# Moved steps, stacked forget weights and seven unsplit weight tiles in a hybrid decoder step

## The chip, the cores and the metric

One Trainium2 chip, two dies of four cores each. The program runs on all eight cores at once, and none talks to another. The time is the device time of the slowest core, in microseconds (us). Engines: TensorE (PE, with PEld its weight loads), VectorE (DVE), ScalarE (ACT), GpSimd (POOL), and SyncE (SP), which only issues transfers.

## The reference

One step of a one-layer decoder, for 512 prompt tokens and 8 sample tokens.

```python
h = rmsnorm(x, g_pre)
qa, ka, va, fa, za, qb, kb, vb, zb, ga, gb = jnp.split(h @ w_in, cuts, axis=-1)
logf = jax.nn.log_sigmoid(fa + b_f)
o_a, o_b, state = attend(...)      # A: 8 heads, logits += C[t] - C[s], C = cumsum(logf); B: dilated, 3 groups x 4 heads
u_a = (o_a * jax.nn.silu(za)) @ w_br_a
u_b = (o_b * jax.nn.silu(zb)) @ w_br_b
merged = jax.nn.sigmoid(ga) * u_a + jax.nn.sigmoid(gb) * u_b
x = x + rmsnorm(merged @ w_out, g_post)
x = x + jax.nn.sigmoid(x @ w_ple_gate) * rmsnorm(p_i @ w_ple, g_ple)
```

## The kernel before

Each core owns 64 prompt tokens and one sample token (66 columns with a copy, `OWN`). It computes keys and values of all 514 columns (`NT`) and everything else for its own 66. All arithmetic is fp32. The weights stream from HBM as 76 tiles of 128 x 1024 fp32 (512 KB), in the order of `SCHED`. Every tile is used in a **split product**: ACT writes `w_hi`, the tile rounded to fp32r (`hi_part`, L939), DVE writes `w_lo = w_raw - w_hi` (`lo_part`, L1118), and PE multiplies hi x hi, hi x lo and lo x hi of both operands (`product`, L584). A wide tile (512 output columns, 66 tokens) takes 6 matmuls of 512 columns. A narrow tile (128 channels as the stationary operand) takes 48 of 256 or 258, or 24 where one half of the tokens is enough.

Each engine walks `SCHED` in order. A step's name says what it is: `KA2` and `VA2` are keys and values of head pair 2 of mixer A, `QA`, `QB`, `QZ`, `zA`, `KO` and `G0` to `G3` are wide tiles (four each; the G are the gates), `vt*` are transposes of values, `sA*`, `pA*` and `oA*` scores, transposed probabilities and outputs of a pair, the same with B for mixer B (`sB0`, `pB0`, ...), `srow`, `sprob`, `sval` and `ssum` are the sample token's attention, `br*`, `out*`, `ple` and `fin*` the tail's products. "Tile 43" below is the tile of that number from 0, here G1's fourth.

What orders the work:
- **Load ring.** SP issues the tile loads in order. Tile n goes into the buffer of the tile nine before it (five at first), once that tile's `w_lo` is done.
- **Split ring.** Four, later six, pairs of `w_hi` and `w_lo`. A tile is converted some 3 to 5 tiles ahead, when the tile that had its pair is multiplied.
- **PSUM.** Four banks for products (jobs), two (`tr`) for transposes and small products (turns), taken in turn. A turn starts on PE when the turn two before it has been read out.
- **Engines are in order.** A conversion that stands ahead of a softmax step on ACT or DVE is done first.
- The forget chain (`forget`, `forget_log`, `forget_sums`) runs on 8 partitions of DVE, and ends in `negC`, which `sA0` needs.
- At the start, column chunk c of `x` (`xT`, 257 KB each, 8 of them) is converted by ACT and DVE (L947, L1143). PE then takes the forget columns of `w_in` (6 small matmuls a chunk) and tile 0 (6 more). Six plain fp32 matmuls ahead of it (`start_clock`) keep PE busy.

Of the kernel before, what the change touches and what calls it, by code (L numbers as in the profile page):

```python
# [136 lines left out]
def split_at(n, engine):  # L137

    if n >= TILE0["ple"] - 1 and n < TILE0["fin0"]:
        return [n + 5] if n < TILE0["ple"] or (engine == "ACT" and n == TILE0["ple"]) else []  # L140
    ahead = lambda t: min(TILES - 1, t + (5 if t >= SPLIT.wider - 3 else 3))
    start = ahead(n - 1) + 1 if n else FIRST
    if n == TILE0["fin0"]:
        start = TILE0["ple"] + (6 if engine == "ACT" else 5)
    return list(range(start, ahead(n) + 1))


POOL_LO = []
# [72 lines left out]
def build(nc, A, O):  # L221
    with ExitStack() as ctx:
# [155 lines left out]
        lo_done, cv, cp = {}, 0, 0  # L378
        for n in range(TILES):
            if n in POOL_LO:  # L380
                cp += 1
                lo_done[n] = (S["lo_p"], cp)
            else:
                cv += 1
                lo_done[n] = (S["lo_v"], cv)
# [93 lines left out]
        def _(pool):  # L479
            own = Tally(s_p, pool)  # L480
            G = nc.gpsimd
            pool.dma_start(pt_i[:, :], A["pages"].to_broadcast([P, PAGES])).then_inc(S["pt"], 16)
# [47 lines left out]
            for s in SCHED:  # L530
                for i in range(TILES_OF[s]):
                    for n in split_at(TILE0[s] + i, "POOL"):
                        if n in POOL_LO:
                            lo_part(n)
# [1031 lines left out]
```

## Time and profile before

| | us |
|---|---|
| median of three runs (lowest to highest) | 258.68 (258.1 to 260.96) |
| the profiled execution | 256.79 |
| its span, slowest core (core 4) | 254.5 |
| spans of the eight cores | 249.2 to 254.5 |
| PE busy, DVE busy, ACT busy | 235.3, 165.6, 129.9 |

The span runs from the first to the last instruction of a core; the other 2.3 us of the execution lie around it. A matmul's busy time in the page overlaps that of the next one, so that the rate of a stretch is read from its first and last start. The chain of waits goes back from the last instruction over whatever released each step.

### The profile page before, as it was taken

What the parts mean: (1) busy time and instruction counts of PE and PEld (TensorE: products, weight loads), DVE (VectorE), ACT (ScalarE), POOL (GpSimd) and SP (SyncE); (2) the same over time, 40 slices, a digit from 0 to 9 for tenths busy, and PEclk for the clock granted to TensorE, in tenths of its full rate; (3) what the DMA queues carried; (4) which work ended last, traced back from release to release, by engine and by line L of the source; (5) the groups of instructions that cost most, each with busy time, mean ns of one, the idle gap of its engine ahead of it and who ended that gap; (6) DMA issues with size and microseconds to landing.
All of it is one profiled execution on the core that took longest, in us unless ns stands there. A gap on an engine that the chain in (4) does not pass through costs nothing.

```text
span 254.5 us, 3755 instructions; the slowest of 8 cores (249.2 to 254.5 us)
## 1 busy us (share of the span) xinstructions
PE 235.3 (92%) x1418; PEld 177.4 (70%) x1418; DVE 165.6 (65%) x297; ACT 129.9 (51%) x196; POOL 37.1 (15%) x51
## 2 busy tenths in 40 slices
PE   7499999989999999989999999997979998798794
PEld 6289958945976879676969969974664554454474
DVE  1394897997434804750384868449970689859793
ACT  3586278408234512742371267535736096396651
POOL 3100359300000008575000000000000030000000
PEclk9869999989999999999998998899997998798799
DMA  7898839999902943998999959945570229999001
GB/s 89 237 249 306 230 109 332 160 234 267 328 37 85 270 145 107 337 202 149 250 177 321 332 167 281 324 162 165 183 282 30 85 62 279 332 343 251 10 0 43
DMA packets 17285, 50.59 MB, mean 199 GB/s; under 512 B 4673, under 2 KB 4933, under 8 KB 17124
## 3 DMA queue, kind: packets, MB, share of 16 engines
q1 hardware_dynamic: 14852, 43.12, 56.1%
q0 software_dynamic: 2128, 7.20, 13.3%
q8 instruction: 11, 0.18, 0.3%
q10 hardware_dynamic: 288, 0.04, 0.1%
q14 instruction: 6, 0.05, 0.1%
HBM read 49.38 MB, written 3.32 MB: 207 GB/s over the span
## 4 chain that ended last, share of the span: by engine, by line
PE 69%; DVE 19%; ACT 4%; issue 4%; DMA 3%; SPq 0%; DVEq 0%; ACTq 0%
PE pj L584 53%; DVE w_lo L1118 10%; DMA xT<-in_xT 3%; ACT w_hi L939 2%; PE tr L812 2%; PE tr L920 2%; PE sc L773 2%; PE sc L772 1%; PE pj L605 1%; PE tr L761 1%; PE tr L749 1%; PE tr L793 1%; DVE probT L1266 1%; PE tr L597 1%; PE sc L783 1%
## 5 line engine op out<-in xcount | busy, mean ns | idle before, releaser
L1118 DVE TENSOR_TENSOR w_lo<-w_raw,w_hi 128x1024 fp32r<-128x1024 f32 x75 | 89.8, 1226 | 27.0 <-ACT w_hi L939 26.8
L939 ACT ACTIVATE w_hi<-w_raw 128x1024 fp32r<-128x1024 f32 x75 | 76.6, 1050 | 26.3 <-PE pj L584 24.3
L584 PE MATMUL pj<-h_hi,w_hi 128*128 128x258 f32 (+1 forms) x224 | 66.0, 295 | 0.1
L584 PE MATMUL pj<-h_hi,w_lo 128*128 128x258 f32 (+1 forms) x224 | 64.6, 289 | 0.0
L584 PE MATMUL pj<-h_lo,w_hi 128*128 128x258 f32 (+1 forms) x224 | 64.4, 287 | 0.0
L584 PEld LDWEIGHTS pj<-h_hi,w_hi 128*128 128x128 f32 x224 | 43.9, 196 | 3.3 <-issue 1.5
L584 PEld LDWEIGHTS pj<-h_lo,w_hi 128*128 128x128 f32 x224 | 44.1, 197 | 0.0
L584 PEld LDWEIGHTS pj<-h_hi,w_lo 128*128 128x128 f32 x224 | 44.0, 196 | 0.0
L584 PE MATMUL pj<-w_hi,h_hi 128*66 128x512 f32 x72 | 29.6, 412 | 0.2 <-DVE w_lo L1118 0.2
L584 PE MATMUL pj<-w_lo,h_hi 128*66 128x512 f32 x72 | 28.9, 402 | 0.0
L584 PE MATMUL pj<-w_hi,h_lo 128*66 128x512 f32 x72 | 28.9, 401 | 0.0
L584 PE MATMUL pj<-w_hi,m_hi 128*66 128x512 f32 (+1 forms) x40 | 15.3, 384 | 2.6 <-DVE st_a L1308 2.1
L1010 ACT ACTIVATE prob<-prob,neg_max 128x512 f32<-128x512 f32 (+1 forms) x6 | 4.7, 778 | 24.1 <-DVE neg_max L1235 15.4
L584 PEld LDWEIGHTS pj<-w_hi,h_hi 128*66 128x66 f32 x72 | 10.1, 140 | 8.7 <-issue 1.4
L584 PE MATMUL pj<-w_hi,m_lo 128*66 128x512 f32 (+1 forms) x40 | 15.5, 386 | 0.0
L584 PE MATMUL pj<-w_lo,m_hi 128*66 128x512 f32 (+1 forms) x40 | 15.1, 379 | 0.0
L584 PEld LDWEIGHTS pj<-w_hi,h_lo 128*66 128x66 f32 x72 | 10.1, 140 | 7.2 <-issue 0.6
L584 PEld LDWEIGHTS pj<-w_lo,h_hi 128*66 128x66 f32 x72 | 10.1, 141 | 5.9 <-issue 0.4
L540 POOL DMA_DIRECT2D x_own<-in_xo x1 | 0.6, 601 | 86.1 <-PE pj L584 86.1
L1078 ACT ACTIVATE oT<-tr 64x64 f32<-64x64 f32 x6 | 1.3, 218 | 19.6 <-PE tr L812 13.2
L1143 DVE SCALAR_TENSOR_TENSOR h_lo<-xT,g_pre,h_hi 128x514 fp32r<-128x514 f32 x8 | 6.0, 752 | 7.8 <-ACT h_hi L947 7.8
L584 PEld LDWEIGHTS pj<-w_hi,m_hi 128*66 128x66 f32 x40 | 6.1, 151 | 5.7 <-issue 4.1
(298 smaller groups left out, 329.6 us busy)
## 6 DMA issues: line engine op xcount, KB each, us to landing
w_raw<-in_w SPq DMA_DIRECT2D x75, 512.0 KB, 6.4
xT<-in_xT SPq DMA_DIRECT2D x8, 257.0 KB, 8.6
out_buf<-in_buf POOLq DMA_DIRECT2D x6, 256.0 KB, 11.5
out_buf<-in_buf POOLq DMA_DIRECT2D x3, 254.0 KB, 9.2
toep<-gen_dram POOLq DMA_DIRECT2D x4, 176.0 KB, 9.7
w_raw<-in_w SPq DMA_DIRECT2D x2, 256.0 KB, 7.3
kv_buf<-in_buf POOLq DMA_DIRECT2D x2, 256.0 KB, 6.5
x_own<-in_xo POOLq DMA_DIRECT2D x1, 264.0 KB, 6.1
```

Of the source, the lines that this page charges most:

```text
L584: ins = mm(out, lhs[a], rhs[b], start=first and i == 0, stop=last and i == 2)
L597: return mm(out, col.to_broadcast([P, P]), ident, start=True, stop=True)
L605: mm(open_job(s)[0:BH, 0:c1 - c0], relb[:, g * BH:(g + 1) * BH], tables[:, c0:c1], start=True, stop=True).then_inc(S["job"], 1)
L749: ins = nc.tensor.transpose(b[:, k * OWN:(k + 1) * OWN], src, ident[0:OWN, 0:OWN])
L761: ins = nc.tensor.transpose(b[:, k * P:(k + 1) * P], v[:, LEAD_IN + k * P:LEAD_IN + (k + 1) * P], ident)
L773: mm(b[:, :], sel(p, AH), negC[:, :], start=False, stop=True).then_inc(S["score"], 1)
L812: ins = mm(b[:, 0:P], v[:, p, k, :], probT[u % 2][:, k, :], start=k == 0, stop=u < AP_ and k == KB - 1)
L920: ins = mm(b[0:AH, 0:AW], prob_s[:, p * AH:(p + 1) * AH], kv_past[:, p, AW:2 * AW], start=p == 0, stop=p == PAGES - 1)
L939: af(hi_of(n)[:, :], raw(n)[:, :], ACT.Copy).then_inc(S["hi"], 1)
L1010: af(prob[u % 2][:, 0:w], prob[u % 2][:, 0:w], ACT.Exp, bias=nm, scale=-1.0, accum_out=den[:, 0, u % 2:u % 2 + 1]).then_inc(S["ex"], 1)
L1118: V.tensor_tensor(lo_of(n)[:, :], raw(n)[:, :], hi_of(n)[:, :].bitcast(F32), ALU.subtract).then_inc(S["lo_v"], 1)
L1143: V.scalar_tensor_tensor(h_lo[:, c, :], xT[:, c, :], g_pre[:, c:c + 1], h_hi[:, c, :].bitcast(F32), ALU.mult, ALU.subtract).then_inc(S["hl ...
```

## The change

- The steps stand in another order (`ORDER`, with a wide step cut in pieces by `:n`). `sA0` comes after QB instead of before it, `srow` before G1 instead of after `sB1`, and `pB0`, `sB1`, `oB0`, `sprob`, `pB1`, `svalA`, `oB1` and `svalB` stand between single tiles of G1 to G3. `ssum` and DVE's `gated` move a tile or two in G3.
- The forget chain's sums are cut in two: `fsA` after KA1 and `fsB` after VA1. Before, both stood after QA's last tile.
- Seven tiles (`WHOLE`: 43, 46, 49, 52, 66, 67 and 68) aren't converted. PE multiplies them in plain fp32, two matmuls of 512 columns in place of six (`whole`), with `h_own`, `og`, `pT` or `x_first` as the other operand. POOL writes `h_own`, 528 elements a partition. Their load buffers come free when PE has used them.
- Forget weights hi and lo stand side by side in one stationary operand of 40 columns. A chunk takes 4 small matmuls for 6; ACT copies two more pieces, and POOL adds the halves.
- POOL's four short loads (`pt_i`, `relb`, `bf`, `self_bias`) wait for tile 0's `w_hi`; `tables` for the forget sum.
- PE gets 3 plain fp32 matmuls of 256 columns after chunk 0 and 4 ahead of `tx0`, whose results are not used.
- The last sigmoids of the gates G2 and G3 are taken out of PSUM directly.

```diff
-SCHED = ["f", "ms", "KA0", "rs", "VA0", "QA", "gen0", "KA1", "vtA0", "tQA", "VA1", "sA0", "QB", ...
+ORDER = ["f", "ms", "KA0", "rs", "VA0", "QA", "gen0", "KA1", "fsA", "vtA0", "tQA", "VA1", "fsB", "QB", "gen1", "vtA1", "sA0", "KA2", "pA0", "VA2", "oA0", "sA1", "gen2", "QZ",
...
+         "oA3", "G0", "later", "KB1", "VB1", "KO", "KN0", "KN1", "tKO", "vtB", "VN0", "VN1", "sB0", "vtN", "srow", "G1:2", "pB0", "sB1", "G1:2",
+         "oB0", "sprob", "G2:1", "pB1", "G2:1", "svalA", "G2:1", "oB1", "G2:1", "svalB", "G3:1", "ssum", "G3:3", "br0", "br1", "tm0", "out0", "tm1", "out1", "ple",
...
+WHOLE = [TILE0[s] + i for s, i in (("G1", 3), ("G2", 2), ("G3", 1), ("br0", 0), ("ple", 0), ("ple", 1), ("fin0", 0))]
+SPLIT = Ring(4, 2, TILE0["VN1"], WHOLE)
...
-SOFTMAX = {"QB": 0, "QZ": 1, "zA": 2, "G0": 3, "G1": 4, "G2": 5}
+SOFTMAX = {"KA2": 0, "QZ": 1, "VA3": 2, "KB0": 3, "G1": 4}
...
                 if RAW.before[n] is not None:
-                    sp.wait_ge(*lo_done[RAW.before[n]])
+                    last = RAW.before[n]
+                    sp.wait_ge(*(tile_done if last in WHOLE else lo_done)[last])
...
+            G.memset(qA[:, :, :, :], 0.0)
+            G.memset(qB[:, :, :, :], 0.0).then_inc(S["zero"], 1)
+            pool.wait_ge(S["hi"], 1)
             pool.dma_start(pt_i[:, :], A["pages"].to_broadcast([P, PAGES])).then_inc(S["pt"], 16)
...
-            pool.wait_ge(S["started"], 1)
+            for job in JOBS_OF["f"]:
+                emptied(pool, job)
+            pool.wait_ge(S["fx"], 2)
+            G.tensor_tensor(fx[:, :], fx[:, :], fe[:, :], ALU.add).then_inc(S["fsum"], 1)
             pool.dma_start(tables[:, :], A["tables"]).then_inc(S["table"], 16)
...
+            def whole(out, x, n, k, first, last):
+                return mm(out, x, raw(n)[:, k * GRP:(k + 1) * GRP], start=first, stop=last)
+
+            def ready(n):
+                pe.wait_ge(*((s_w[RAW.slot[n]], 16 * RAW.use[n]) if n in WHOLE else lo_done[n]))
...
+            def keep_running(count):
+                pe.wait_ge(s_scf[SCORE["B1"] % 2], SCORE["B1"] // 2 + 1)
+                for i in range(count):
+                    mm(sc[0][:, 0:GRP // 2], ident, const[:, 0:GRP // 2], start=True, stop=True)
...
+                        if k < 2:
+                            both = wf[:, c, :, :].rearrange("p a b -> p (a b)")
+                            if c:
+                                mm(b[0:AH, 0:hi - lo], wf[:, c, 0, :], h_lo[:, c, lo:hi], start=False, stop=False)
+                            ins = mm(b[0:5 * AH, 0:hi - lo], both, h_hi[:, c, lo:hi], start=c == 0, stop=c == DC - 1)
...
+                    if c == 0:
+                        start_clock(3)
...
                 if s == "ple":
-                    pe.wait_ge(S["pl"], 1)
+                    pe.wait_ge(S["xo"], 32)
...
+                            ins = whole(b[0:OWN, :], pT[:, j, :], n0 + i, j, j == 0, j == PAIR - 1)
...
+                    if s == "tx0":
+                        keep_running(4)
...
+                if s == "tx0":
+                    af(x_first[:, :, :], grid(b, PAIR), ACT.Copy).then_inc(S["xfirst"], 1)
                 af(m_hi[:, 4 * i:4 * i + 4, :], grid(b, 4), ACT.Copy).then_inc(S["mh"], 1)
...
-                elif s == "QA":
+                elif s == "fsA":
                     forget_sums()
+                elif s == "fsB":
+                    forget_curve()
```

On PE ahead of G1, the first product being `sB0` (names: `sc`, `tr` and `pj` are PSUM banks, `lg_a` and `lg_b` logits of the sample token). Before:

```order
L783 MATMUL sc<-kB,qB 128x512 [waits s_free0,s_free3,s_used1,s_free2,s_scf0,s_free1]
L785 MATMUL sc<-kN,qB 128x128 [waits s_scf1]
L786 MATMUL sc<-kO,qB 128x66
L857 MATMUL tr<-const,vN 128x128 [waits s_free2,s_used0]
L857 MATMUL tr<-const,vN 128x128 [waits s_free3]
L584 MATMUL pj<-w_hi_82,h_hi 66x512 [waits s_lo_v,s_free0]
```

And now:

```order
L834 MATMUL sc<-kB,qB 128x512 [waits s_free0,s_free3,s_used0,s_used1,s_free2,s_scf0,s_free1]
L836 MATMUL sc<-kN,qB 128x128 [waits s_scf1]
L837 MATMUL sc<-kO,qB 128x66
L910 MATMUL tr<-const,vN 128x128 [waits s_free2,s_used0]
L910 MATMUL tr<-const,vN 128x128 [waits s_free3]
L943 MATMUL tr<-const,lg_a 8x128 [waits s_used1,s_lga]
L943 MATMUL tr<-const,lg_a 8x128 x3
L949 MATMUL tr<-const,lg_b 4x128 [waits s_used0,s_self_in]
L949 MATMUL tr<-const,lg_b 4x128
L949 MATMUL tr<-const,lg_b 4x32
L951 MATMUL tr<-selfq_a,const 8x1 x4
L604 MATMUL pj<-w_hi_82,h_hi 66x512 [waits s_lo_v,s_free0]
```

The sample's rows have moved ahead of G1. `lg_b` takes the transpose bank of `vN` (`s_used0`), two turns on.

On ACT at the same place, now (before, three more conversions and the gate's copy followed `vN_tok`, and the rows' exponentials came after `prob_140`):

```order
L1067 ACTIVATE prob_139,den<-prob_139,neg_max 128x706 [waits s_pn,s_mx]
L1137 ACTIVATE vN_tok<-tr 128x256 [waits s_use]
L994 ACTIVATE w_hi_81<-w_raw_58 128x1024 [waits s_job,s_w4]
L1036 ACTIVATE row_a,st_a<-row_a,st_a 8x513 [waits s_rowx]
L1038 ACTIVATE row_b,st_b<-row_b,st_b 4x291 [waits s_rowx]
L994 ACTIVATE w_hi_82<-w_raw_54 128x1024 [waits s_tile,s_w0]
L1067 ACTIVATE prob_140,den<-prob_140,neg_max 128x706 [waits s_pn,s_mx]
```

Behind `vN_tok`, tile 48's conversion (`w_hi_82`) now stands after the two exponentials.

On SP, the loads of tiles 52 to 60, now. Before, each of them waits for `s_lo_v`:

```order
L446 DMA w_raw_69<-in_w 128x1024 [waits s_job]
L446 DMA w_raw_70<-in_w 128x1024 [waits s_lo_v]
L446 DMA w_raw_71<-in_w 128x1024 [waits s_lo_v]
L446 DMA w_raw_72<-in_w 128x1024 [waits s_tile]
L446 DMA w_raw_58<-in_w 128x1024 [waits s_lo_v]
L446 DMA w_raw_54<-in_w 128x1024 [waits s_lo_v]
L446 DMA w_raw_55<-in_w 128x1024 [waits s_tile]
L446 DMA w_raw_56<-in_w 128x1024 [waits s_lo_v]
L446 DMA w_raw_57<-in_w 128x1024 [waits s_lo_v]
```

The waits for `s_job` and `s_tile` are those for tiles 43, 46 and 49, multiplied on PE; the loads behind them wait as well.

## Rows read from the trace of the kernel before

**Rows 1.** The page's first line.

```profile
span 254.5 us, 3755 instructions; the slowest of 8 cores (249.2 to 254.5 us)
```

**Rows 2.** Chain of waits, core 4 (start us, us, what), the start.

```profile
1.69 8.69 DMA xT<-in_xT
...
11.97 12.47 PE pj L584 x84
24.43 1.01 PE tr L627 x10
```

**Rows 3.** Starts of transfers in the first 40 us, core 4: KB, us to landing.

```profile
relb<-in_rel_bias POOLq DMA_DIRECT2D x1, 1.5 KB, 8.0
```

**Rows 4.** PE's L627, which makes `ms`, on core 5: ns min/median/max, first and last start.

```profile
L627 PE MATMUL tr<-const,sq_sum x10: 164/250/250, 19.8 to 20.7; 128*128 128x1 f32 x10
```

**Rows 5.** Stretches of core 4: busy (x) by engine, clock, DMA share, GB/s.

```profile
12.00:17.00 5.00, 5.00 (x24) 4.09 (x25) 5.00 (x9) 4.88 (x10) 1.17 (x2) 0.50 0.97 218
...
132.00:148.00 16.00, 16.00 (x125) 15.44 (x124) 10.54 (x18) 4.04 (x7) 0.00 (x0) 0.93 0.93 309
...
192.00:200.00 8.00, 8.00 (x25) 2.60 (x24) 1.86 (x3) 4.57 (x6) 0.00 (x0) 0.83 0.00 0
...
216.00:230.00 14.00, 11.94 (x48) 6.97 (x48) 10.62 (x16) 9.13 (x12) 0.00 (x0) 0.86 1.00 337
```

**Rows 6.** Chain of waits, mixer A: the wait ahead of `sA0`, wide tiles, a plain fp32 score.

```profile
51.87 0.83 issue
...
54.84 7.23 PE pj L584 x24
...
79.06 5.68 PE pj L584 x24
...
93.46 0.86 PE sc L772 x2
```

**Rows 7.** DVE in order of time, the end of the forget chain.

```profile
49.78 0.68 DVE L1216 TENSOR_TENSOR f_rest<-wrap,f_row 8x512 f32<-8x512 f32 x1
...
51.22 1.27 DVE L1219 TENSOR_TENSOR negC<-f_rest,f_wrap 8x64 f32<-8x64 f32 x4
```

**Rows 8.** What PE waited for: us in total, times, longest.

```profile
PE tr L906 <- DVE probT L1266: 1.6, 1, 1.6
...
PE tr L749 <- DVE probT L1266: 1.2, 1, 1.2
PE tr L793 <- DVE prob L1259: 0.9, 1, 0.9
PE tr L890 <- DVE probT L1266: 0.8, 1, 0.8
```

**Rows 9.** ACT and DVE in order of time, around G1.

```profile
170.51 0.36 ACT L1072 ACTIVATE vN_tok<-tr 128x256 f32<-128x256 f32 x1
170.77 3.89 ACT L939 ACTIVATE w_hi<-w_raw 128x1024 fp32r<-128x1024 f32 x4
...
181.50 0.72 ACT L981 ACTIVATE row_a<-row_a,st_a 8x513 f32<-8x513 f32 x1
...
174.32 0.59 DVE L1259 TENSOR_SCALAR prob<-prob,den 128x706 f32<-128x706 f32 x1
...
180.11 0.43 DVE L1429 COPY row_b<-tr 4x288 f32<-4x288 f32 x1
...
181.75 1.20 DVE L1118 TENSOR_TENSOR w_lo<-w_raw,w_hi 128x1024 fp32r<-128x1024 f32 x1
```

**Rows 10.** The tile's view of `w_raw` from 190 us on.

```profile
L429 SPq DMA_DIRECT2D w_raw<-in_w x14: 327/328/328, 200.4 to 228.4; - x14
...
DMA to landing us min/median/max: 3.5/11.0/12.9
```

**Rows 11.** Chain of waits, the tail.

```profile
231.93 1.22 DVE w_lo L1118
...
238.05 12.24 PE pj L584 x66
```

More of the change, by code:

```diff
@@ L94 @@
     TURNS_OF[_s] = {"vtB": ["vtB0", "vtB1"], "pB0": ["pB0", "pB0n"], "pB1": ["pB1", "pB1n"], "qbcB": ["qbcB", "qbcC"],
-                    "srow": ["rowA", "rowB"], "sval": ["svalA", "svalB"], "sprob": ["sprob"]}.get(
-                        _s, [] if TILES_OF[_s] or _s in ("f", "rs", "e") or _s[:3] == "gen" or _s[:2] in ("sA", "sB") else [_s])
+                    "srow": ["rowA", "rowB"]}.get(
+                        _s, [] if TILES_OF[_s] or _s in ("f", "rs", "e", "fsA", "fsB") or _s[:3] == "gen" or _s[:2] in ("sA", "sB") else [_s])
 TILE0, _n = {}, 0
@@ L131, with conversions @@
 RAW = Ring(5, 4, TILE0["KO"] + 2)
-SPLIT = Ring(4, 2, TILE0["VN1"])
+WHOLE = [TILE0[s] + i for s, i in (("G1", 3), ("G2", 2), ("G3", 1), ("br0", 0), ("ple", 0), ("ple", 1), ("fin0", 0))]
+SPLIT = Ring(4, 2, TILE0["VN1"], WHOLE)
 FIRST = 2
 HALF = D // 2
[L137 to L148, printed above, removed]
-FINAL = ((0, GRP), (GRP, GRP + GRP // 2), (GRP + GRP // 2, D))
-SOFTMAX = {"QB": 0, "QZ": 1, "zA": 2, "G0": 3, "G1": 4, "G2": 5}
+def conversions():
+    split = [n for n in range(TILES) if n not in WHOLE]
+    steps, step = {}, 0
+    for n in split[FIRST:]:
+        before = SPLIT.before[n]
+        step = max(step, (SPLIT.wider - 3 if n >= SPLIT.wider else 0) if before is None else before + 1)
+        if step >= TILE0["ple"]:
+            step = max(step, TILE0["fin0"])
+        steps.setdefault(step, []).append(n)
+    return steps, {n: k + 1 for k, n in enumerate(split)}
+CONVERT, RANK = conversions()
+FINAL = ((0, GRP), (GRP, GRP + GRP // 2), (GRP + GRP // 2, D))
+SOFTMAX = {"KA2": 0, "QZ": 1, "VA3": 2, "KB0": 3, "G1": 4}
+PLAN, _at = [], {}
+for _s in ORDER:
+    _s, _, _n = _s.partition(":")
+    _a = _at.get(_s, 0)
+    _at[_s] = _a + (int(_n) if _n else TILES_OF[_s])
+    PLAN.append((_s, _a, _at[_s]))
+assert all(_at[_s] == TILES_OF[_s] for _s in SCHED)
 BLOCKS = CORES + 2 + 1
@@ L377, in build @@
                 n += 1
[L378 to L385, printed above, removed]
+        lo_done = {n: (S["lo_v"], RANK[n]) for n in RANK}
         raw = lambda n: w_raw[RAW.slot[n]]
@@ L529, in _ @@
             copies = [(0, 0, BUF[0] - 1)] + [(g, a, min(a + P, BUF[g] - 1)) for g in (1, 2) for a in range(0, BUF[g], P)]
[L530 to L534, printed above, removed]
+            for s, a, b in PLAN:
+                if b < TILES_OF[s]:
+                    continue
                 if s == "slots":
@@ L718, in project @@
                     return
-                b = open_job(s)
-                if s == "fin0":
-                    pe.wait_ge(S["ml"], 3)
-                for i in range(TILES_OF[s]):
-                    if s == "G3" and i == 1:
-                        own_heads()
-                    pe.wait_ge(*lo_done[n0 + i])
+                b = pj[JOB[s] % NPJ] if first_tile else open_job(s)
+                for i in range(first_tile, end_tile):
+                    if s == "fin0" and i == 0:
+                        pe.wait_ge(S["xfirst"], 1)
+                    elif s == "fin0" and i == 1:
+                        pe.wait_ge(S["ml"], 3)
+                    elif n0 + i in WHOLE:
+                        pe.wait_ge(S["hown"], 1)
+                    ready(n0 + i)
                     if s == "fin0" and i == TILES_OF[s] // 2:
@@ L730, in project @@
                         x = (m_hi[:, c, :], m_lo[:, c, :]) if s[:3] == "fin" else (h_hi[:, c, 0:OWN], h_lo[:, c, 0:OWN])
-                        ins = product(b[0:OWN, :], x, moving(n0 + i, j), c == 0, c == DC - 1)
+                        if n0 + i in WHOLE:
+                            ins = whole(b[0:OWN, :], x_first[:, c, :] if s == "fin0" else h_own[:, c, :], n0 + i, j, c == 0, c == DC - 1)
+                        else:
+                            ins = product(b[0:OWN, :], x, moving(n0 + i, j), c == 0, c == DC - 1)
                     ins.then_inc(S["job"] if i == TILES_OF[s] - 1 else S["tile"], 1)
@@ L816, in outputs @@
                 ins.then_inc(S["use"], 1)
-            for s in SCHED:
+            for s, first_tile, end_tile in PLAN:
                 if s == "f":
-                    start_clock()
+                    start_clock(6)
                     first_projections()
@@ L1365, in own_a @@
                 V.tensor_copy(v_self[:, :], vA[:, :, 0]).then_inc(S["self_a"], 1)
-            for s in SCHED:
-                for i in range(TILES_OF[s]):
-                    for n in split_at(TILE0[s] + i, "DVE"):
+            for s, first_tile, end_tile in PLAN:
+                for i in range(first_tile, end_tile):
+                    for n in CONVERT.get(TILE0[s] + i, ()):
                         lo_part(n)
```

146 lines of the change are left out of this document (80 added, 66 removed), and 4 rows, old and new, of tables (ORDER, SCHED).

## The prediction

> **What bounds the kernel now.** I read the page's first line, then the chain of waits from the start, then busy time by stretch, and what PE waited for. The slowest core's span is 254.5 us [rows 1], and PE is in the chain nearly throughout. Three places cost it time.
>
> The start. The second chunk of `x` lands 10.4 us in, `ms` begins at 24.43 [rows 2], and between 12 and 17 us PE's granted clock is 0.50 [rows 5]. Core 5 has `ms` at 19.8 [rows 4], 4.6 us earlier. Four short loads of POOL run in those microseconds; `relb`, 1.5 KB, takes 8.0 us [rows 3].
>
> The softmax steps. PE waits 1.6, 1.2, 0.9 and 0.8 us for them [rows 8], and 0.83 ahead of `sA0` [rows 6], where DVE ends `negC` at 52.49 [rows 7]. The wide step begun at 54.84 takes 7.23 us, one at full clock 5.68 [rows 6]: the lower clock after that wait costs 1.55.
>
> The tail. From 192 to 200 us nothing is loaded, and from 216 to 230 the 16 DMA engines are busy all the time at 337 GB/s [rows 5], while SP issues 14 tiles from 200.4 on, which take 11.0 us each to land [rows 10]. The chain's last part goes over `w_lo` at 231.93 to `fin0` at 238.05 [rows 11]. So the tail goes by the load stream, and PE by it.
>
> **The change, against core 4's span.**
>
> *Start.* Of the 84 small matmuls from 11.97 to 24.44 [rows 2] 14 go; at full clock each takes some 0.12 us (12.47 less the 2.5 that the half clock cost in 5 us, by 84), which gives −1.7. The three `start_clock` matmuls (256 columns, 0.43 us each as half of 0.86 [rows 6]) fall into the wait for chunk 1. The 2.5 us of half clock go if they keep PE running, and the chunks land earlier if the short loads had held them up. Bounds: −1 (chunks as late as before, the next chunk's conversion then ends last) to −4.6 (core 4 becomes as core 5). I take the middle, **−3.0**.
>
> *Forget chain.* Both halves of it are done before QB is, so the 0.83 ahead of `sA0` goes. But `fsB` stands on DVE ahead of the conversion of QB's fourth tile: after VA1 (51.87) come a drain of 0.37, two `f_rest` 1.44, `negC` 1.27 [rows 7], a short one of 0.2 and `w_lo` 1.20 [rows 9], to 56.35, when PE wants the tile at 51.87 + 3 x 1.42 = 56.1. So PE waits 0.3, perhaps 1.3. Bounds: −2.4 (0.83 and 1.55 both go) to +1.0 (a new wait of 1.3, and a lower clock for longer). I take **−1.0**.
>
> *`tQB`.* `pA2` and `oA2` stand earlier, so the 1.2 [rows 8] goes: **−1.2** (0 if another step is late in its place).
>
> *The weave in G1 to G3.* Now `lg_b`'s transposes wait for `vN_tok`, which ends at 170.87 [rows 9]. PE would be ready for them at 168.9 (before, it went on into G1 then): 2.0 us of wait. They take 0.8, to 171.7, and G1's first two tiles take 2 x 1.42, so PE is ready for `pB0` at 174.5. Its probabilities come later. DVE reads the rows out and reduces them (from 180.11 to 181.75 before [rows 9], 1.64): 173.3. ACT's two exponentials of the rows take 1.0 (0.72 for the first [rows 9]), the `w_hi` behind them 0.97 (a quarter of 3.89), `w_lo` 1.20, and the normalisation 0.6 [rows 9]: 177.1. PE waits 2.6. I put `sprob` at 0.9 (0 to the 1.6 of before). Gone are the waits of 1.6, 0.9 and 0.8 [rows 8], and 1.55 for the lower clock that followed the 1.6. A whole tile takes two plain fp32 matmuls of 0.86 [rows 6], 1.72 for 1.42, three times ahead of `br0`: 0.9. Sum: 2.0 + 2.6 + 0.9 + 0.9 − 4.85 = +1.5. `br0` starts at about 207.4 (205.9 before). By itself this wouldn't count in the tail, as the loads end last; but it does by what they wait for.
>
> *The load stream.* Before, tiles to 61 were in SBUF by 192 [rows 5]. Now tile 58's load waits until tile 49 is multiplied, which is `br0`'s start less two tiles: 207.4 − 2.8 = 204.6. From there 16 tiles (58 to 73, 0.524 MB each) and 0.88 MB of `x_own`, `pT`, `g_post` and `g_ple` must come, 9.27 MB. A lone load takes 3.5 us at the least [rows 10], 1.9 more than its bytes at 337 GB/s. At a rate between 309 and 337 [rows 5], say 325, they take 28.5 us, so tile 73 is there at 204.6 + 1.9 + 28.5 = 235.0. Its `w_hi` and `w_lo` (2.2) stand ahead of `out`'s norm on DVE: 237.2, where DVE was free at 233.15 [rows 11]. That is +4.0. At 337 it is +3.0, at 309 +5.5.
>
> The Trainium skill (DMA: Bandwidth & Descriptors, Specifications) gives about 358 GB/s as one core's share of HBM. By it the 9.27 MB would take 25.9 us for 28.5, and the time would be 253.9; the row of 337 with all 16 engines busy speaks against it.
>
> *Tail behind it.* ACT writes `x_first` from PSUM, 0.5 less ahead of `fin0`. `keep_running`'s four matmuls are done well ahead of `tx0`. If `fin0` runs at full clock it saves 1.55 of the 12.24 [rows 11] and pays 0.3 for its whole tile. So the end moves by 4.0 − 0.5 − 1.55 + 0.3 = +2.3 at full clock, and by +3.8 if the clock falls as before. I take **+3.0**; bounds −1.5 (the stream doesn't end last and PE's own +1.5 is covered, with the drop and `x_first` gained) and +5.3 (309 GB/s and the drop).
>
> *Hidden edits.* POOL's `h_own` (528 elements) and `fsum` lie beside PE's products; the `tables` load comes later and must be there for `gen0`, with 3 us to spare by my count. A late one would cost what it is late. ACT's direct sigmoids save DVE or ACT tenths off the path.
>
> Sum: −3.0 − 1.0 − 1.2 + 3.0 = **−2.2**. The profiled execution (256.79) would go to 254.6; it is 1.9 below the median of the runs, 258.68, and the same difference taken from that gives **256.5**. Differences of over 1% (2.6 us) can be told from no change.
>
> **Rivals.**
> - *The loads don't end last* (0.21). Before, loads that were 11 us under way [rows 10] may just have been issued early, and a faster stream may be had. For it: between 192 and 200 nothing moved though PE worked. Against it: the share of 1.00 from 216 to 230 [rows 5]. Then the tail gives −0.5, and the sum is −3.0 − 1.0 − 1.2 − 0.5 = −5.7: 253.0.
> - *The gated stream costs more than the rest brings* (0.21). Its place is SP's wait for tile 49. From a landing of tile 73 later than about 237 the change is slower than before, its gains of 5.2 included. With 309 GB/s [rows 5], the half clock kept in `fin0`, 1 us more of waits in G1 to G3 (`sprob` 1.6, `rowB` 2.3) and only −2.0 at the start: −2.0 − 1.0 − 1.2 + 5.3 + 1.0 = +2.1; with the start's −1 it is +3.1. I put it at 261.3.
> - *The short loads don't hold `x` up* (0.18). Cores 3 and 4 may have late chunks for another reason; then the change doesn't do there what it seems to, the start gives −1.0 and the sum is −0.2: 258.5. The spread of `ms` over cores (19.8 and 24.43 [rows 2, 4]) with the same program speaks for a cause outside it.
>
> **How the numbers follow.** The forecast itself, 0.40, has 254 to 259 as its own range. From 252 to 261.5 it holds the rivals' middle values; a rate above 370 and a slow tail with no start gain are left out. Faster by over 1% (below 256.1): 0.20 of the first rival, 0.19 of the forecast, 0.02 of the third: 0.41. Slower by over 1% (above 261.3): half of the second rival, and what waits I haven't seen may add: 0.20. Within 1%: 0.39.
>
> **What would show it.** `ms` before 22 us on the slowest core, and no stretch at 0.5 before it, for the start; no wait ahead of `sA0`, and one of 0.3 to 1.3 us at QB's fourth tile; waits of about 2.0 at `lg_b`'s transposes and 2.6 at `pB0`; tile 58's load issued some 3 us ahead of `br0`, a full DMA share for some 28 us behind it, and `base` of `out`'s norm 30 us after `br0`'s start for 27 before. It is wrong if the DMA share falls well before tile 73 is due, if the waits in G1 to G3 are under 3 us in all, or if `sprob` or `svalA` wait for something that I haven't costed.

## The result and the profile after the change

The changed kernel takes 266.42 us (median of four runs, 264.33 to 270.33) where the kernel before, run beside it, takes 258.55. The ratio is 1.0252, with a 95% interval of 1.02 to 1.0305: slower. The forecast was 256.5, in a range of 252.0 to 261.5. Medians are of all executions; ratios and intervals, here and below, leave out the slow ones, most of them with one die at a lower clock than the other. The profiled execution took 264.33, 7.5 more than the 256.79 of before.

The page's first lines, and PE's clock in 40 slices (tenths):

```profile
span 262.5 us, 3717 instructions; the slowest of 8 cores (253.1 to 262.5 us)
PE 238.7 (91%) x1402; PEld 178.2 (68%) x1402; DVE 159.9 (61%) x289; ACT 124.4 (47%) x191; POOL 38.9 (15%) x53
...
PEclk9998999899799999999988888997999987588999
```

The span of the slowest core has grown from 254.5 to 262.5 [rows 1], while DVE has 5.7 us less to do and ACT 5.5 less. The chain of waits of core 5 (start us, us, what) tells where to look:

```profile
43.46 17.86 DMA w_raw<-in_w
61.35 1.07 ACT w_hi L994
...
67.98 1.11 PE tr L844 x4
...
177.75 1.11 PE tr L844 x4
...
211.53 11.54 DMA w_raw<-in_w
223.10 1.07 ACT w_hi L994
...
226.12 5.36 PE pj L604 x12
```

Before, no load of weights stood in the middle of the chain. Now there are two, of 17.9 and 11.5 us. What PE waited for on core 5 (us in total, times, longest), to be set beside [rows 8]:

```profile
PE pj L604 <- DVE st_a L1365: 6.9, 1, 6.9
PE tr L844 <- DVE prob L1316: 5.3, 2, 2.8
PE tr L949 <- ACT vN_tok L1137: 2.0, 1, 2.0
...
PE tr L959 <- DVE row_b L1354: 1.1, 1, 1.1
```

The order of PE's matmuls is fixed, so the first matmul of each tile can be found in the trace. The table cuts the span there, each piece from the first matmul of one tile to that of another, in us; ranges are those of the eight cores:

| piece | what is in it | before, core 4 | before, all | after, core 5 | after, all |
|---|---|---|---|---|---|
| 0 to tile 1 | start | 25.3 | 20.8 to 25.3 | 21.6 | 20.2 to 23.9 |
| 1 to 12 | QA to QB | 38.5 | 38.0 to 38.5 | 37.9 | 37.7 to 38.9 |
| 12 to 14 | KA2, VA2, pA0, oA0 | 15.2 | 15.2 | 19.7 | 15.5 to 20.4 |
| 14 to 31 | QZ to KB1 | 62.5 | 61.9 to 62.5 | 61.3 | 60.5 to 61.3 |
| 31 to 53 | VB1 to G3 | 65.8 | 64.7 to 66.9 | 70.2 | 67.9 to 72.6 |
| 53 to 57 | br0, br1 | 7.1 | 7.1 | 6.9 | 6.7 to 8.2 |
| 57 to 58 | ahead of out0 | 3.8 | 3.8 | 8.7 | 6.9 to 8.7 |
| 58 to 68 | out, ple | 19.9 | 19.9 to 20.3 | 21.1 | 19.8 to 21.1 |
| 68 to 75 | fin | 11.4 | 10.6 to 12.2 | 10.1 | 10.1 to 10.3 |

Between the slowest cores these differences add up to +8.0: −3.7, −0.6, +4.5, −1.2, +4.4, −0.3, +4.9, +1.2, −1.2.

**The wait at tile 12.** ACT in order of time on core 5 (start us, us, what, idle before and its end), around `sA0`:

```profile
50.62 1.06 ACT L994 ACTIVATE w_hi<-w_raw 128x1024 fp32r<-128x1024 f32 x1 [0.51 <-PE pj L604]
60.05 1.06 ACT L994 ACTIVATE w_hi<-w_raw 128x1024 fp32r<-128x1024 f32 x1 [8.36 <-DMA w_raw<-in_w]
61.35 1.06 ACT L994 ACTIVATE w_hi<-w_raw 128x1024 fp32r<-128x1024 f32 x1 [0.24 <-DMA w_raw<-in_w]
62.31 0.67 ACT L1103 ACTIVATE own_tok<-pj,rs 66x512 f32<-66x512 f32 x1
...
64.31 0.73 ACT L1067 ACTIVATE prob<-prob,neg_max 128x512 f32<-128x512 f32 x1 [0.33 <-DVE neg_max L1292]
```

ACT stands idle for 8.4 us for tile 13's load, issued at 42.33, and `sA0`'s exponential (64.31) is queued behind the conversions of tiles 13 and 14. Before, it stood ahead of them. DVE has the same order: `neg_max`, for which the exponential waits last, comes behind the `w_lo` of both tiles.

```profile
61.14 2.53 DVE L1174 TENSOR_TENSOR w_lo<-w_raw,w_hi 128x1024 fp32r<-128x1024 f32 x2 [5.63 <-ACT w_hi L994]
...
64.19 0.08 DVE L1292 DVE_READ_ACCUMULATOR2_ANT neg_max<- 128x1 f32 x1
```

PE then waits 2.5 us at `pA0`, and its granted clock falls to the lower level, 0.50 from 68 to 71 us (1.2 GHz).

**The wait ahead of `out0`.** ACT and DVE of core 5:

```profile
214.29 1.06 ACT L994 ACTIVATE w_hi<-w_raw 128x1024 fp32r<-128x1024 f32 x1 [0.52 <-PE pj L604]
221.06 1.06 ACT L994 ACTIVATE w_hi<-w_raw 128x1024 fp32r<-128x1024 f32 x1 [5.71 <-DMA w_raw<-in_w]
222.02 0.37 ACT L1047 ACTIVATE m_hi<-tr 128x264 fp32r<-128x264 f32 x1
...
222.15 1.23 DVE L1174 TENSOR_TENSOR w_lo<-w_raw,w_hi 128x1024 fp32r<-128x1024 f32 x1 [4.00 <-ACT w_hi L994]
224.19 1.23 DVE L1174 TENSOR_TENSOR w_lo<-w_raw,w_hi 128x1024 fp32r<-128x1024 f32 x1 [0.81 <-ACT w_hi L994]
225.33 0.42 DVE L1362 TENSOR_TENSOR m_lo<-tr,m_hi 128x264 fp32r<-128x264 f32 x1
```

The same pattern again: `m_hi` and `m_lo`, which `out0` needs, stand behind the conversions of tiles 61 and 62 on in-order engines. Tile 61's load waits for tile 52's product, is issued at 211.2 and lands at 221. `out0`'s own first tile, 58, had been ready since 212.8; PE starts it at 226.12.

### The profile page after: what moved, and what is told of

It reads as the page before. It is cut to its first block, busy times and chain, and to the rows that moved or that the text cites. A ratio compares the mean times of both kernels' runs of the same rounds, so it can differ in the third digit from the quotient of the medians.

```text
span 262.5 us, 3717 instructions; the slowest of 8 cores (253.1 to 262.5 us)
## 1 busy us (share of the span) xinstructions
PE 238.7 (91%) x1402; PEld 178.2 (68%) x1402; DVE 159.9 (61%) x289; ACT 124.4 (47%) x191; POOL 38.9 (15%) x53
## 4 chain that ended last, share of the span: by engine, by line
PE 61%; DMA 11%; DVE 9%; ACT 4%; issue 3%; SPq 0%; DVEq 0%; ACTq 0%
PE pj L604 43%; DMA w_raw<-in_w 11%; PE pj L609 4%; DVE w_lo L1174 4%; ACT w_hi L994 2%; PE tr L863 2%; PE tr L844 2%; PE tr L974 1%; PE sc L824 1%; PE sc L823 1%; PE sc L834 1%; PE tr L812 1%; PE tr L800 1%; PE tr L625 1%; PE sc L653 1%
## 5 line engine op out<-in xcount | busy, mean ns | idle before, releaser
L1174 DVE TENSOR_TENSOR w_lo<-w_raw,w_hi 128x1024 fp32r<-128x1024 f32 x68 | 82.4, 1231 | 38.4 <-ACT w_hi L994 38.2
L994 ACT ACTIVATE w_hi<-w_raw 128x1024 fp32r<-128x1024 f32 x68 | 70.4, 1053 | 54.5 <-PE pj L604 35.4
L604 PE MATMUL pj<-h_hi,w_hi 128*128 128x258 f32 (+1 forms) x224 | 66.6, 297 | 0.6 <-DVE w_lo L1204 0.6
L604 PEld LDWEIGHTS pj<-h_hi,w_hi 128*128 128x128 f32 x224 | 44.9, 200 | 3.4 <-issue 1.5
L604 PEld LDWEIGHTS pj<-h_lo,w_hi 128*128 128x128 f32 x224 | 45.0, 201 | 0.0
L604 PEld LDWEIGHTS pj<-h_hi,w_lo 128*128 128x128 f32 x224 | 44.9, 201 | 0.0
L604 PE MATMUL pj<-w_hi,h_hi 128*66 128x512 f32 x66 | 27.7, 419 | 1.2 <-DVE w_lo L1174 1.2
L604 PE MATMUL pj<-w_hi,h_lo 128*66 128x512 f32 x66 | 26.5, 402 | 0.0
L604 PE MATMUL pj<-w_lo,h_hi 128*66 128x512 f32 x66 | 26.5, 401 | 0.0
L604 PE MATMUL pj<-w_hi,m_lo 128*66 128x512 f32 (+1 forms) x38 | 14.3, 377 | 0.0
L1067 ACT ACTIVATE prob<-prob,neg_max 128x512 f32<-128x512 f32 (+1 forms) x6 | 4.7, 778 | 17.9 <-DVE neg_max L1310 11.0
L1143 ACT ACTIVATE oT<-tr 64x64 f32<-64x64 f32 x6 | 1.3, 216 | 18.9 <-PE tr L863 16.1
L844 PE MATMUL tr<-const,prob 128*128 128x128 f32 x24 | 4.7, 326 | 5.6 <-DVE prob L1316 5.3
```

The source lines that it names most:

```text
L604: ins = mm(out, lhs[a], rhs[b], start=first and i == 0, stop=last and i == 2)
L844: ins = nc.tensor.transpose(b[:, k * P:(k + 1) * P], prob[u % 2][:, k * P:(k + 1) * P], ident)
L994: af(hi_of(n)[:, :], raw(n)[:, :], ACT.Copy).then_inc(S["hi"], 1)
L1067: af(prob[u % 2][:, 0:w], prob[u % 2][:, 0:w], ACT.Exp, bias=nm, scale=-1.0, accum_out=den[:, 0, u % 2:u % 2 + 1]).then_inc(S["ex"], 1)
L1174: V.tensor_tensor(lo_of(n)[:, :], raw(n)[:, :], hi_of(n)[:, :].bitcast(F32), ALU.subtract).then_inc(S["lo_v"], 1)
```

## The experiments

The theory after the result: (1) the change loses where a late load stands ahead of a softmax or merge step on ACT, at tile 13 through the new place of `sA0`, and at tile 61 through the whole tiles, which hold their load buffers until PE has used them; (2) the weave in G1 to G3 costs by its own waits. Rivals: the start, the rate of the loads, the clock. "Changed kernel" is the one measured above.

**Four whole tiles split again**

```diff
-WHOLE = [... ("G1", 3), ("G2", 2), ("G3", 1), ("br0", 0), ("ple", 0), ("ple", 1), ("fin0", 0))]
+WHOLE = [... ("ple", 0), ("ple", 1), ("fin0", 0))]
```

> The changed kernel, but tiles 43, 46, 49 and 52 are split again; only 66, 67 and 68 stay whole. Theory: the loads of tiles 58 to 61 no longer wait for a product, so tile 61 is in SBUF long before br0, its w_hi doesn't hold m_hi up on ACT, and out0's first product starts 3.8 us after br1's last tile starts, as before the change, where the changed kernel has 6.9 to 8.7. With 0.3 us saved by each of the four tiles the time falls by 4 to 5.5 us, from 266.4 to about 261.5. Rival: the wait ahead of out0 comes from the later gates and the later merge on DVE; then it stays at 7 to 8 us and the time falls by 1 at most.

Measured 259.98 (median of ten), 1.0032 of before (0.9984 to 1.0079). The changed kernel has 1.0252 (1.02 to 1.0305). The piece 57 to 58 is 3.8 us on all eight cores, 6.9 to 8.7 in the changed kernel. So the wait ahead of `out0` comes from the whole tiles. The piece 12 to 14 is still 15.5 to 21.7.

**`sA0` ahead of QB**

```diff
-"VA1", "fsB", "QB", "gen1", "vtA1", "sA0", "KA2", "pA0", "VA2", "oA0", "sA1", "gen2", "QZ", "vtA2", "pA1",
+"VA1", "fsB", "sA0", "QB", "gen1", "vtA1", "pA0", "KA2", "oA0", "sA1", "VA2", "gen2", "QZ", "pA1", "vtA2",
```

> The changed kernel with sA0, pA0, KA2, oA0, sA1, VA2, pA1 in their old places around QB and QZ (the forget chain stays in its two new pieces, the whole tiles stay). Theory: in the changed kernel ACT has w_hi of tiles 13 and 14 ahead of sA0's exponentials, and these tiles land late; with sA0 ahead of QB the exponentials come first. The stretch from tile 12 to tile 14 on PE is then 15.2 us on every core, where the changed kernel has 15.5 to 20.4; some 0.5 to 1 us comes back ahead of sA0. The time falls by 2 to 4 us, to about 263.5. Rival: PE itself waits for tile 13's load; then the stretch stays above 17 us on some cores and the time within 1 us of 266.4.

Measured 268.91, ratio 1.0442 (1.0372 to 1.0512): slower still. The piece 12 to 14 is 15.2 us on every core, as expected, but 7 to 12 is 23.1 to 24.6 for 16.6. PE waits at `sA0` for the forget chain's second piece, which DVE takes up only when VA1 is out (PE, then DVE, core 6):

```profile
57.76 2.05 PE L823 MATMUL sc<-kA,qA 128*128 128x512 f32 x2 [4.41 <-issue]
...
56.32 1.24 DVE L1276 TENSOR_TENSOR negC<-f_rest,f_wrap 8x64 f32<-8x64 f32 x4
```

My "0.5 to 1 us comes back" was wrong: with the chain cut in two, `sA0` can't stand there.

**`sA0` within QB**

```diff
-"VA1", "fsB", "QB", "gen1", "vtA1", "sA0", "KA2",
+"VA1", "fsB", "QB:2", "sA0", "QB:2", "gen1", "vtA1", "KA2",
```

> The changed kernel with sA0 between QB's second and third tile, so that sA0's exponentials stand on ACT ahead of w_hi of tiles 13 and 14. Theory: PE waits 1 to 2.5 us for negC in QB, and the stretch from tile 12 to 14 is 15.2 us on every core; from tile 7 to tile 14 it is 33 to 34.5 us on every core, for 32.0 to 38.3 of the cores with sA0 behind QB. The slowest cores gain 3, the time falls by 1 to 3 us. Rival: tile 13's load itself ends last; the stretch from 12 to 14 stays above 17 on some cores.

Measured 262.43, ratio 1.0226 (1.018 to 1.0272). The median is 4 us below the changed kernel's, but the intervals of the ratios overlap. 12 to 14 is 15.5 on six of eight cores, 16.6 and 18.6 on two, and 7 to 12 grew by 0.2 to 3.3. The order matters, but a late tile 13 can still be felt.

**`vtN` ahead of `sB0`**

```diff
-"VN0", "VN1", "sB0", "vtN", "srow",
+"VN0", "VN1", "vtN", "sB0", "srow",
```

> The changed kernel with vtN ahead of sB0, so that ACT copies vN_tok ahead of sB0's exponentials. Theory: lg_b's transposes wait for vN_tok 2.0 us in the changed kernel; now the wait is under 0.6 us, and the half clock that follows it on some cores goes too. The stretch from tile 31 to tile 40 falls by 1.5 to 3 us, the time by 1.5 to 2 us. Rival: the rows' transposes then wait for lg_a or lg_b, or pB0 waits longer by what was gained; the time stays within 0.7 us.

Measured 262.88, ratio 1.0225 (1.0157 to 1.0294). 31 to 40 is 27.8 us on every core, for 29.1 in the changed kernel where its clock is full, but `pB0`'s wait is 3.4 us on core 4, where the run with the four tiles split has 1.8 on its core 4. The time alone can't decide it, since start and piece 12 to 14 differ from run to run; a later run, "And `vtN` first", repeats it with the four tiles split and the copies paced.

**Short loads early**

```diff
             ...
-            pool.wait_ge(S["hi"], 1)
             pool.dma_start(pt_i[:, :], ...)
```

> The changed kernel with POOL's four short loads issued at once, not behind tile 0's w_hi (they still stand behind the two memsets). Theory A, that short loads hold up x: tile 1 starts on PE about 1 to 2 us later in the mean of the cores (21.9 in the changed kernel, 23.0 before it). Theory B, that the spread between cores comes from elsewhere: the mean stays within 0.5 us of 21.9 and the spread of some 3.7 us stays.

Measured 266.78, ratio 1.0325 (1.02 to 1.045). Tile 1 starts at 22.8 in the mean of the cores (20.2 to 27.3), at 21.7 in the changed kernel (not 21.9, as the expectation has it), and at 22.2 to 22.7 in the profiles of the other three runs beside it, which have the short loads late. The difference is within what runs of the same start show: inconclusive, and no sign of the 3 us that I gave it.

**Copies paced**

```diff
                 if s in SHARED and copies:
+                    pool.wait_ge(S["job"], JOB[s + "b"] + 1)
                     copy_rows(*copies.pop(0))
```

> The changed kernel, but each of POOL's output copies (256 KB, HBM to HBM) waits for the product of the step at which it stands, where seven of them were issued one behind the other at about 40 us. Theory: these copies hold tile 13's and 14's loads up, and ACT, in order, holds sA0's exponentials behind w_hi of both; with the copies apart the stretch from tile 12 to tile 14 on PE is 15.5 us on nearly every core (15.5 to 21.6 so far), and the time falls by 2 to 4 us from some 266. Rival: the loads are late for POOL's reads of kv_buf and lf_past, or for what the other cores move; then the stretch still reaches 18 to 20 us on some cores, and the time stays within 1 us.

Measured 262.16, ratio 1.0215 (1.0167 to 1.0262). Again the median is 4 us lower and the intervals overlap; what pacing is worth in time is seen below, with the four tiles split. The piece 12 to 14 is 15.5 us on all eight cores. Here tile 13's conversion no longer waits for its load (ACT, core 4):

```profile
51.15 1.06 ACT L995 ACTIVATE w_hi<-w_raw 128x1024 fp32r<-128x1024 f32 x1 [0.34 <-PE pj L605]
52.53 1.06 ACT L995 ACTIVATE w_hi<-w_raw 128x1024 fp32r<-128x1024 f32 x1 [0.33 <-PE pj L605]
```

What each queue moved from 40 to 56 us (packets, MB, share of the 16 engines) and the median landing of the weight loads in it, first of the changed kernel (core 5):

```profile
q0 software_dynamic: 458, 2.31, 73.9%
q1 hardware_dynamic: 302, 1.11, 26.3%
...
w_raw<-in_w SPq DMA_DIRECT2D x5, 512.0 KB, 13.5
```

and of this one (core 4):

```profile
q1 hardware_dynamic: 532, 1.94, 48.7%
q0 software_dynamic: 360, 1.64, 37.2%
...
w_raw<-in_w SPq DMA_DIRECT2D x5, 512.0 KB, 7.7
```

POOL's queue (q0) had three quarters of the DMA engines' time while tiles 13 and 14 were due. In all seven profiles with the copies paced and `sA0` behind QB, 12 to 14 is 15.5 us on every core; in the five with the copies at once and `sA0` behind QB the slowest core has 19.4 to 21.7. So it is the copies, issued at once, that make tile 13 late enough to be felt. It isn't always early with them apart: in the run with the four tiles split as well, ACT of core 2 waits for it until 55.8, for 60.0 on core 5 of the changed kernel.

**Old order in the gates, in two steps.** First the steps and DVE's and ACT's softmax places, with the four tiles split:

```diff
-"sB0", "vtN", "srow", "G1:2", "pB0", "sB1", "G1:2", "oB0", "sprob", "G2:1", "pB1", "G2:1", "svalA", ... "G3:1", "ssum", "G3:3",
+"sB0", "vtN", "G1", "pB0", "sB1", "srow", "G2", "oB0", "pB1", "sprob", "oB1", "svalA", "svalB", "ssum", "G3",
```

> Tiles 43, 46, 49 and 52 split again, and the steps from sB0 to G3 in their old order (srow behind sB1, whole wide steps, svalA and svalB behind oB1), all else as in the changed kernel. To be compared with the run where these four tiles alone are split. Theory: the weave costs 2 to 5 us; PE's stretch from tile 31 to tile 53 is 64.7 to 67 us, as before the change, for 67.9 to 71.0, and the time is 3 us lower, about 255. Rival: the stretch grew for the clock or for the conversions, not for the order; it stays at 68 or more and the time at about 258.

Measured 259.98, ratio 1.0141 (0.9945 to 1.0336): no clear gain. 31 to 53 is 69.6 to 69.8 us, where the order of before gave 64.7 to 66.9. The rival seemed right. But ACT's sigmoids had stayed in their new place, at G2's third tile (core 4):

```profile
178.25 1.28 ACT L1079 ACT_TABLE_LOAD   x1
179.54 0.53 ACT L1079 ACTIVATE sig_z<-zT 128x396 f32<-128x396 f32 x1
179.98 1.04 ACT L1082 ACTIVATE gates<-gates 66x1024 f32<-66x1024 f32 x1
180.93 1.04 ACT L994 ACTIVATE w_hi<-w_raw 128x1024 fp32r<-128x1024 f32 x1
```

There they stand ahead of `w_hi` and `oB0`'s copy, for which PE waits 2.7 us. The same with the copies paced and `sA0` within QB:

> The former, and with it the copies paced and sA0 in the middle of QB. What then stays of the change: the start, the stacked forget weights, the two pieces of the forget chain, mixer A's order from pA0 on, whole tiles 66, 67 and 68. Theory: against before, the stretch 12 to 14 is as before, 19 to 31 is 1.4 shorter, 58 to 75 is 2.5 shorter, the start about 0.5 earlier: the time is 3 to 5 us below before, about 254. Rival: the gains are taken back by the start and by a load stream that ends no earlier; it comes out within 1 us of before.

Measured 258.59, ratio 1.0011 (0.9964 to 1.0058): the rival. 31 to 53 is again 69.5 to 70.8, and 67 to 68 is 4.8 to 8.3. Then with the sigmoids back behind `svalB` (and `sA0` in the changed kernel's place):

```diff
+                elif s == "svalB":
+                    af(sig_z[:, :, :], zT[:, :, :], ACT.Sigmoid).then_inc(S["sigm"], 1)
...
+                    af(gates[:, 0:3, :], gates[:, 0:3, :], ACT.Sigmoid).then_inc(S["sigm"], 1)
```

> Tiles 43, 46, 49 and 52 split, copies paced, steps from sB0 to G3 in their old order, and now ACT's sigmoids behind svalB too, as before the change. Theory: what kept 40 to 53 at 44.2 us in the run with the old order was ACT's table load and sigmoids (2.8 us) ahead of w_hi and oT; without them the stretch from tile 31 to 53 is 64.7 to 66.5 us, as before. With 1.4 gained from 19 to 31 and 2 to 3 from 58 to 75 the time is 3 to 5 us below before, about 254. Rival: the tail is bound by the load stream; what PE gains ahead of it comes back as a longer stretch from 67 to 68 (6 to 8 us) and half clock behind it, and the time is within 1 us of before.

Measured 253.79, ratio 0.9857 (0.9818 to 0.9896): faster than before by 1.4%. Part of the rival holds too: 67 to 68, the wait for `x1`, is 4.3 to 7.1 us. 31 to 53 is 66.6 to 68.2, still some 2 us above before. The order isn't quite the old one: `ssum` stands ahead of all of G3, where it stood behind G3's first tile. PE idles 0.6 us there, and G3's first tiles then run at a lower clock (PE in order of time, then 195 to 200 us, with the clock third from the end; core 3):

```profile
191.37 1.02 PE L792 MATMUL tr<-const,row_a 8*128 8x1 f32 x8 [0.55 <-issue]
...
195.00:200.00 5.00, 5.00 (x18) 2.79 (x17) 3.12 (x4) 3.23 (x4) 0.00 (x0) 0.75 0.33 109
```

**Only two things undone, the weave kept**

> The changed kernel with two things undone or mended only: tiles 43, 46, 49 and 52 split, and POOL's copies paced. The weave stays. Theory: out0's wait and the wait between tiles 12 and 14 are both gone (3.8 and 15.5 us on every core), which gives back 5.5 and 2 to 3 us of 266: about 257.5, within 1 us of before. What is then left of the loss is the weave's (31 to 53 at 68 to 71 for 64.7 to 66.9), which just covers the gains. Rival: the weave costs nothing once the clock is out of it, and the time is 254 to 255.

Measured 254.04, ratio 0.9863 (0.982 to 0.9907), with 57 to 58 at 3.8 and 12 to 14 at 15.5 on every core. The run with the four tiles split alone had 1.0032 (0.9984 to 1.0079): pacing the copies is worth 1.7%, some 4 us, clear of the noise. So the rival is nearer in time, though not because the weave is free: 31 to 53 is 67.8 to 69.5, in the mean of the cores 0.9 us more than in the former run and 2.7 more than in the kernel before. 67 to 68 is 4.3 to 6.6, less than in the former run, and the time is the same.

**And `vtN` first**

> The former with vtN ahead of sB0, so that vN_tok is copied ahead of the exponentials. Theory: 31 to 40 is 27.8 us for 29.1, but pB0's wait grows by part of it (3.4 for 1.8 us in the runs so far): 0.5 to 1.3 us faster than the former, about 256.8. Rival: pB0's wait takes all of it, and the half clock behind it more; the same or slower.

Measured 257.31 (253.46 to 264.85), ratio 0.988 (0.9831 to 0.993), the interval of the former: same. 31 to 40 falls by 1.3 and 40 to 53 grows to 38.1 to 42.5 from 38.7 to 40.4. `pB0`'s wait takes the gain.

**The kernel before, copies paced**

> The kernel before, with nothing but POOL's output copies paced by PE's steps. Theory: before the change sA0 and its exponentials stand ahead of the late tiles 13 and 14, the stretch from tile 12 to 14 is 15.2 us on every core with or without the copies apart, and the time stays within 1 us of before. So the copies cost only in the new order. Rival: the copies slow other loads too (tile 8 to 16, or the lower clock behind sA0's wait), and before becomes 2 us or more faster.

Measured 257.24, ratio 0.9962 (0.9913 to 1.0011): no difference that can be told. The copies cost nothing in the old order; the new place of `sA0` let them be felt.

**Which of the four tiles** (all with the copies paced)

```diff
-("ple", 0), ("ple", 1), ("fin0", 0)                                      all four split, 254.04
+("G1", 3), ("G2", 2), ("ple", 0), ("ple", 1), ("fin0", 0)                43, 46 whole
+("G1", 3), ("G2", 2), ("br0", 0), ("ple", 0), ("ple", 1), ("fin0", 0)    43, 46, 52 whole
+("G1", 3), ("G2", 2), ("G3", 1), ("ple", 0), ("ple", 1), ("fin0", 0)     43, 46, 49 whole
```

> The changed kernel with copies paced and tiles 49 and 52 split, 43 and 46 still whole. Theory: the loads behind 43 and 46 (52 and 55) wait for a product 20 us or more ahead of their use; it costs nothing, and out0 starts 3.8 us after br1's last tile as with all four split. Time 253.5 to 254.5. Rival: any load that waits for a product delays all behind it on SP enough to make tile 61 late; then 57 to 58 is above 5 us.

> Copies paced, tile 49 split, 43, 46 and 52 whole. Theory: tiles 58 to 60 are loaded early, so tile 61, whose load waits for tile 52's product at about 208, has the DMA nearly alone but for x_own and the three behind it, and lands 4 to 6 us later: 57 to 58 is 3.8 to 5 us, and the time about 254.5. Rival: one whole tile at the place of 52 is enough for the whole wait; 57 to 58 stays at 7 us or more and the time at 258 or more.

> Copies paced, tile 52 split, 43, 46 and 49 whole. Theory: tiles 58 to 61 are all issued when tile 49 is multiplied (about 203) and land within 9 us, by 213: 57 to 58 is 3.8 to 5 us, and the time about 254.5. Rival: the wait behind 49 is the costly one, since four tiles and x_own then come at once; 57 to 58 is 6 us or more and the time 257 or more.

Measured 261.27 (ratio 1.0169, 1.0069 to 1.027), 259.56 (no ratio) and 263.09 (1.0234, 1.0161 to 1.0308). 57 to 58 is 3.8 to 7.7, 6.4 to 8.8 and 3.8 to 9.1 us. All three theories fell. Tiles 43 and 46, which I had held harmless, cost 7 us by themselves (the ratio was 0.9863 with all four split); which further tile is whole makes no clear difference. SP is in order: with 43 whole, the load of tile 52 goes out at 178.9 and not at 158.9. Busy times by engine, clock, DMA share and GB/s of both kernels in the same stretches, first all four split (core 2):

```profile
156.00:180.00 24.00, 19.17 (x124) 14.19 (x122) 14.31 (x43) 11.19 (x20) 0.00 (x0) 0.93 0.55 182
...
206.00:230.00 24.00, 21.43 (x92) 11.67 (x91) 20.76 (x25) 16.66 (x21) 0.52 (x1) 1.00 0.91 277
```

then 43 and 46 whole (core 3):

```profile
156.00:180.00 24.00, 19.19 (x121) 13.89 (x119) 13.11 (x37) 9.93 (x17) 0.00 (x0) 0.93 0.22 78
...
206.00:230.00 24.00, 17.51 (x75) 10.04 (x74) 16.48 (x21) 11.88 (x14) 0.35 (x1) 0.86 0.99 303
```

From 156 to 180 it loads 78 GB/s for 182. What isn't loaded then must come in the tail, where the DMA engines go from 0.91 to 0.99. It shows at tile 61 or 62 (57 to 58 is up to 7.7 us) or at the end of the stream (67 to 68 is up to 9.8). So by these traces it isn't one late tile, but a long pause in the loads ahead of the tail. No run holds the loads back with the tiles split, so that something else of the whole tiles has a part in it isn't ruled out.

## Why the prediction was wrong

*Bound.* Right in that the tail goes by the load stream: with tiles 43 and 46 whole the DMA engines are at 0.99 there, and the time rises. That the pause of 8 us before [rows 5] was slack no run has tested.

*Start, −3.0.* The slowest core's part is −3.7, but the mean of `ms`'s successor, tile 1, over the cores went from 23.0 to 21.7 only, and other runs of the same start have means of 21.9 to 22.7 and single cores at 24 to 26. I took the difference of one core in one execution for a cause that the change removes. The size came out by chance; early short loads gave no clear difference.

*Forget chain, −1.0.* Tiles 1 to 12 took 0.6 less, within its bounds: 7 to 12 fell by 1.2 (17.9 to 16.7), but 1 to 7 grew by 0.6, for which there was no term. **The step that failed is what was left out of it:** moving `sA0` behind QB also moved its exponentials behind the conversions of tiles 13 and 14 on ACT, and its `neg_max` behind them on DVE. The order of the instructions showed that; I looked on DVE at the chain and at QB's fourth tile only, and didn't ask when tile 13 lands. +4.5 us on the slowest core.

*`tQB`, −1.2.* Right: 14 to 31 fell by 1.2.

*Weave, +1.5.* The waits were forecast at 2.0 for `vN_tok`, 2.6 at `pB0` and 0.9 at `sprob`, and measured at 2.0, 2.8 and 1.1: right. **The size of the term is what failed**: the piece grew by 4.4, and by 4.0 and 4.1 in the mean of the cores of either die. I struck out 1.55 for the lower clock of before and let no new wait bring one; but from 170 to 205 us the mean granted clock is 0.95 on core 4 before and 0.95 on core 5 now. About 1.3 more is a clock that was lower with PE busy all the time. These are 133 to 163 us of cores 5 and 0 of the changed kernel (busy by engine, clock, DMA share, GB/s):

```profile
133.00:163.00 30.00, 30.00 (x202) 27.16 (x202) 19.25 (x30) 13.67 (x17) 0.00 (x0) 0.81 0.81 267
...
133.00:163.00 30.00, 27.90 (x212) 24.41 (x211) 18.78 (x33) 15.30 (x20) 0.00 (x0) 1.00 0.66 230
```

From tile 31 to 40 core 5 needs 31.5 us and core 0 29.1, 2.4 more. But before the change core 4 needed 26.8 and core 0 25.7, for the same reason (0.89 and 1.00 in these 30 us), so that only the 1.3 between the two differences can be part of the 4.4. It isn't the change's: in the 15 profiles of the experiments no core has this clock, and with the four tiles split and the copies paced 31 to 53 is still 2.7 above before, where the forecast without the whole tiles is 0.6 (2.0 + 2.6 + 0.9 − 4.85). The Trainium skill (TensorE: Matmul & The Clock Gate, Seeing it yourself) tells of a peak-current limiter that takes a whole die to 13/16 of the clock. The trace agrees with the level, 0.81, but not with the whole die: from 134 to 138 us cores 4 and 5 are at 0.81 and all others at 1.00, from 140 to 149 cores 6 and 7 are too, and from 151 to 163 cores 2 and 3 of the other die, with cores 0 and 1 still at 1.00.

*Load stream, +4.0.* **The second step that failed is the place and size of this term.** I let it begin with tile 58 and end at `out`'s norm, and took tiles 43 and 46 as free, since their loads are due long before their use. The runs show 7 us for these two alone (261.27 for 254.04). In the changed kernel the price fell due at `m_hi`, 4.9 us ahead of `out0`, since ACT and DVE work in order and tile 61's conversion stands first, then another 1.2 from 58 to 68. I had the in-order rule in the text for `w_lo` and the norm, but not for `m_hi`.

*Tail, −0.5 − 1.55 + 0.3.* `fin` took 1.2 less on the slowest core, and 67 to 68 0.6 less: right.

The forecast had −2.2 for the sum; +4.5 at tile 12 and about 6 more from tile 31 on than the +3.0 make the 10 us of the miss. The slower rival had one of the two mechanisms, the gated stream, at 0.21, with its place at tile 49, one of several, and its 261.3 is 5 us short; of tile 12 it had nothing. The Trainium skill (DMA: Bandwidth & Descriptors, Specifications) has about 358 GB/s as one core's share of HBM. Over 21 us of the tail, with the DMA engines busy all the time, core 5 stays below it, but for 8 us of these it is above:

```profile
211.00:232.00 21.00, 14.07 (x53) 8.10 (x52) 12.65 (x15) 7.31 (x9) 1.07 (x2) 0.69 1.02 308
222.00:230.00 8.00, 3.88 (x10) 2.16 (x11) 5.96 (x8) 3.50 (x5) 0.00 (x0) 0.50 1.02 372
```

## What to carry to other kernels

Where an edit keeps a buffer of an in-order load ring longer, price every load behind it, up to the point where the stream is the bound, and not the one that takes its buffer. Where a step moves on an in-order engine, list what it now stands behind, and ask of each of those when its data lands. And the difference between two cores in one profile isn't a price: look at all cores, and at several executions.

The best kernels of these runs (253.79 and 254.04) keep the stacked forget weights, the pieces of the chain, mixer A's order and the last three whole tiles. The second differs from the changed kernel by two small edits, four tiles split and the copies paced; the first has the old order in the gates besides.
